# A two-block transformer kernel: local changes of order, of splits by halves, and of which engine sums squares

## The edit

It leaves what is computed alone. At the opening the filler matmuls of TensorE read a tile that VectorE fills with ones, instead of the identity matrix that is loaded, and are 16 instead of 10; the transposes of the second tile come in two parts around the first turn of the modulation; and the q tiles, turns and modulation chunks interleave in another order. The small vectors are loaded in two transfers. GpSimd scales a gain before it builds the rope tables instead of scaling the tables. In the normalizations behind the first, tile 1 is scaled in two halves with a semaphore each. ScalarE writes the high part ahead of the last feed-forward straight from PSUM and VectorE the low part, without the `FULL` tile between them. The convolution's first call takes 10 taps instead of 16. Some splits of weights move by a place. In the last stage VectorE sums the squares (`half_square`), no longer ScalarE. The semaphores of the layer norm become one counter. The core of the diff:

```diff
@@ -102,7 +102,8 @@
-    _heads += [(f"{_block}.{_k}", 0) for _head, _block, _k in MOD_AT if _head == _h] + [(_ahead[2 + _h], 0)]
+    _mods = [(f"{_block}.{_k}", 0) for _head, _block, _k in MOD_AT if _head == _h]
+    _heads += [(_ahead[2 + _h], 0)] + _mods if _h == NH - 1 else _mods + [(_ahead[2 + _h], 0)]
...
@@ -477,7 +485,7 @@
-            sp.dma_start(vt[:, :, :], a["vecs"]).then_inc(s["vec_in"], 16)
+            sp.dma_start(vt[:, 0, :], a["vecs"][:, 0, :]).then_inc(s["vec_in"], 16)
...
@@ -491,6 +499,7 @@
+            sp.dma_start(vt[:, 1:3, :], a["vecs"][:, 1:3, :]).then_inc(s["rest_in"], 16)
...
@@ -562,21 +571,23 @@
-            pool.wait_ge(s["rest_in"], 16)
-
-            for w, gat, factor in ((0, HD, float(HD) ** -0.5), (2, 0, 1.0)):
+            chain(pool.tensor_scalar(rope[:, 4, HD:2 * HD], rope[:, 4, HD:2 * HD], float(HD) ** -0.5, None, ALU.mult))
+            pool.wait_ge(s["rest_in"], 32)
+
+            for w, gat in ((0, HD), (2, 0)):
+                if w:
+                    pool.wait_ge(s["x0_lo"], KD - 1)
                 g_ = rope[:, 4, gat:gat + HD]
                 gsw = g_.rearrange("p (i two) -> p i two", two=2)[:, :, ::-1]
                 for t in range(TT):
                     pool.tensor_tensor(rope[:, w, t * HD:(t + 1) * HD], g_,
                                        consts[:, C_COS + t * HD:C_COS + (t + 1) * HD], ALU.mult)
-                    chain(pool.tensor_tensor(
+                    ins = pool.tensor_tensor(
                         rope[:, w + 1, t * HD:(t + 1) * HD].rearrange("p (i two) -> p i two", two=2), gsw,
                         consts[:, C_SIN + t * HD:C_SIN + (t + 1) * HD].rearrange("p (i two) -> p i two", two=2),
-                        ALU.mult))
-                if factor != 1.0:
-                    pool.tensor_scalar(rope[:, w:w + 2, :], rope[:, w:w + 2, :], factor, None, ALU.mult)\
-                        .then_inc(s["tables"], 1)
+                        ALU.mult)
+                ins.then_inc(s["tables"], 1)
+            pool.wait_ge(s["tables"], 2)
...
@@ -667,7 +678,9 @@
-            post(3)
+            for t in range(TT):
+                pool.wait_ge(s["e_ss"], t + 1)
+                power(fri[:, t:t + 1], s["f_ri"])
...
@@ -807,8 +820,11 @@
-                pe.wait_ge(s["xn_ready"], TT * n + t + 1)
-                for k in EDGE_ORDER:
+                for at, k in enumerate(EDGE_ORDER if n < 6 else range(KD)):
+                    if at == 0 and t:
+                        pe.wait_ge(s["xn_half"], EDGES[n] + 1)
+                    if at == (4 if t else 0):
+                        pe.wait_ge(s["xn_ready"], TT * n + t + 1)
...
@@ -912,28 +928,37 @@
+            pe.wait_ge(s["sct_zero"], 1)
+            for _ in range(16):
+                pe.matmul(tp[:, 3, 0:P], modrow[:, 0:P], modrow[:, 0:P], start=True, stop=True)
             pe.wait_ge(s["const_in"], 16)
-            for _ in range(10):
-                pe.matmul(tp[:, 3, 0:P], ident, ident, start=True, stop=True)
             x_transposes(0)
             pe.wait_ge(s["silu_c"], 1)
             first_mod(0)
-            x_transposes(1)
+            x_transposes(1, range(KD // 2))
             first_turn(0)
+            x_transposes(1, range(KD // 2, KD))
+            pe.wait_ge(s["xt_in"], 1)
+            q_tile(0, quarters[:1])
             pe.wait_ge(s["xt_in"], 2)
-            q_tile(0, quarters[:2])
+            q_tile(0, quarters[1:2])
             first_mod(1)
             pe.wait_ge(s["xt_act"], 2)
-            q_tile(0, quarters[2:])
+            q_tile(0, quarters[2:3])
             first_turn(1)
+            q_tile(0, quarters[3:])
             first_mod(2)
-            for k in range(1, KD - 1):
-                early_parts = 2 if k + 2 < KD else 1
-                q_tile(k, quarters[:early_parts])
+            for k in range(1, KD - 3):
+                q_tile(k, quarters[:1])
                 first_turn(k + 1)
-                q_tile(k, quarters[early_parts:])
-                if k + 2 < KD:
-                    first_mod(k + 2)
+                q_tile(k, quarters[1:])
+                first_mod(k + 2)
+            q_tile(KD - 3, quarters[:1])
+            first_turn(KD - 2)
+            first_mod(KD - 1)
+            q_tile(KD - 3, quarters[1:])
+            first_turn(KD - 1)
+            q_tile(KD - 2, quarters)
...
@@ -1102,8 +1128,8 @@
-                        if norm is not None and k % 2 == 0:
-                            x_ready(norm, k // 2)
+                        if norm is not None:
+                            pe.wait_ge(s["bx_lo"], 4 * EDGES[6] + (1, 3, 2, 4, 5, 7, 6, 8)[k])
...
@@ -1321,11 +1347,12 @@
-            x_ready(5, 1)
             for pair in range(H2 // 2):
+                if pair < 2:
+                    x_ready(5, pair)
                 if pair == 2:
                     chunk_ready(SPLIT["wout2"] + 1)
-                mixed(pair // 2, 0, [(pair % 2, 0), (pair % 2, 1)])
+                mixed(pair // 2, 0, [(0, pair % 2), (1, pair % 2)])
...
@@ -1481,11 +1508,11 @@
-            xt_copy(2)
             act.wait_ge(s["xt_in"], 1)
             act.wait_ge(s["affine1"], 1)
             act.activation(FULL[:, 0, :], acc[:, 0, 0:T], ACT.Identity, scale=gainA[:, 0, 0:1],
                            bias=modv[:, 0, 0:1]).then_inc(s["x0"], 1)
+            xt_copy(2)
...
@@ -1624,7 +1651,6 @@
-            splits_to(SPLIT["attnout0"] + 1)
...
@@ -1838,13 +1867,11 @@
-            def x6(k, t, sem):
-                act.activation(FULL[:, k, t * P:(t + 1) * P],
-                               acc[:, X_BANKS[6] + k // 2, (k % 2) * T + t * P:(k % 2) * T + (t + 1) * P],
-                               ACT.Identity, scale=vec("g_ffn2_pre_2", 1, k), bias=0.0).then_inc(s[sem], 1)
-
-            def x6_hi(b):
-                act.copy(xhi[:, 2 * b:2 * b + 2, :], FULL[:, 2 * b:2 * b + 2, :]).then_inc(s["bx_hi"], 1)
+            def x6_hi(k, t):
+                at = slice(t * P, (t + 1) * P)
+                return act.activation(xhi[:, k, at],
+                                      acc[:, X_BANKS[6] + k // 2, :].rearrange("p (k n) -> p k n", k=2)[:, k % 2, at],
+                                      ACT.Identity, scale=vec("g_ffn2_pre_2", 1, k), bias=0.0)
...
@@ -1853,20 +1880,18 @@
-            for k in EDGE_ORDER:
-                if k % 2 == 0:
-                    act.wait_ge(s["bt_act" if k < KD // 2 else "bt_dve"], 4 * EDGES[6] + k // 2 % 2 + 1)
-                x6(k, 0, "x6_act")
+            for b in range(4):
+                act.wait_ge(s["bt_act" if b < 2 else "bt_dve"], 4 * EDGES[6] + b % 2 + 1)
+                x6_hi(2 * b, 0)
+                x6_hi(2 * b + 1, 0).then_inc(s["bx_hi"], 1)
             proj_out(0)
-            for b in range(4):
-                if b < 2:
-                    act.wait_ge(s["bt_act"], 4 * EDGES[6] + 2 + b + 1)
-                    for k in (2 * b, 2 * b + 1):
-                        x6(k, 1, "x6_act")
-                    act.wait_ge(s["x6_act"], 8 + 2 * b + 2)
-                else:
-                    act.wait_ge(s["xf_dve"], 8 * EDGES[6] + 2 * (b - 2) + 2)
-                x6_hi(b)
+            for n, k in enumerate((0, 2, 1, 3, 4, 6, 5, 7)):
+
+                b = k // 2
+                act.wait_ge(s["bt_act" if b < 2 else "bt_dve"], 4 * EDGES[6] + 2 + b % 2 + 1)
+                if k % 2:
+                    act.wait_ge(s["bx_lo"], 4 * EDGES[6] + n - 1)
+                x6_hi(k, 1).then_inc(s["bx_hi"], 1)
...
@@ -1891,9 +1916,6 @@
-                    act.wait_ge(s["e_y"], j + 1)
-                    act.activation(MX[:, t, (j % 2) * 512:(j % 2 + 1) * 512], half(XN, j), ACT.Square,
-                                   scale=float(D) ** -0.5, accum_out=fss2[:, j:j + 1]).then_inc(s["f_ss"], 1)
...
@@ -1939,6 +1961,12 @@
+                if n and t:
+                    to, at = (edge_half(v, t, n, 0) for v in (XN, source))
+                    dve.tensor_scalar(to, at, ri[:, t:t + 1], None, ALU.mult).then_inc(s["xn_half"], 1)
+                    to, at = (edge_half(v, t, n, 1) for v in (XN, source))
+                    dve.tensor_scalar(to, at, ri[:, t:t + 1], None, ALU.mult).then_inc(s["xn_ready"], 1)
+                    return
...
@@ -1990,6 +2018,7 @@
+            dve.memset(modrow[:, 0:P], 1.0).then_inc(s["sct_zero"], 1)
...
@@ -2158,7 +2189,7 @@
-                    conv_taps(16)
+                    conv_taps(10)
...
@@ -2233,12 +2265,10 @@
-            splits_to(SPLIT["g2"] + 9)
             dve.wait_ge(s["c_sig"], 1)
             dve.tensor_tensor(bc[:, 1, :], bc[:, 1, :], XN[:, 0, :], ALU.mult).then_inc(s["c_row"], 1)
             pv_lo(NH - 1)
             mod_out("modB")
-            splits_to(SPLIT["attnout0"] + 1)
...
@@ -2569,24 +2599,21 @@
-            norm_tile(5, 1, "f_x", TT + 2)
-
-            def x6(b):
-                dve.wait_ge(s["bt_dve"], 4 * EDGES[6] + 2 + b - 1)
-                for k in (2 * b, 2 * b + 1):
```

(109 more changed lines are left out.)

## The program it belongs to

```python
def first_block(x, c, ctx, c_ctx, ...):
    sh1, sc1, g1, sh2, sc2, g2 = modulation(c, w_mod[i], b_mod[i])   # silu(c) @ w_mod, 6 parts
    ...
    hx = modulate(rms_norm(x, norm1_g[i]), sh1, sc1)                 # hc likewise from ctx
    qx, kx, vx, ux, gx = project(hx, w_in[i], q_norm_g[i], k_norm_g[i])
    qx = apply_rope(qx, cos, sin)
    kx = apply_rope(kx, cos, sin)
    kc, vc = context_kv(hc, w_in[i], k_norm_g[i])
    attn_x = block_attention(qx, concat([kc, kx]), concat([vc, vx]))
    mix_x = merge_branches(attn_x, ux, gx, ...)   # also a 31-tap convolution, layer norm, two gates
    x = x + g1 * mix_x
    hx2 = modulate(rms_norm(x, norm2_g[i]), sh2, sc2)
    x = x + g2 * conv_glu_ffn(hx2, ...)           # width 2816
    return rms_norm(x, final_g)

def second_block(x, p, ...):
    h = h + 0.5 * rms_norm_2(swiglu(rms_norm_2(h, g_ffn1_pre), ...), g_ffn1_post)
    ...                                           # stick-breaking and banded attention -> mixed
    h = h + rms_norm_2(mixed @ w_out[i], g_mix_post[i])
    f = swiglu(rms_norm_2(h, g_ffn2_pre[i]), w_ffn2_gate[i], w_ffn2_up[i], w_ffn2_down[i])
    h = h + 0.5 * rms_norm_2(f, g_ffn2_post[i])
    e = (p[i] @ w_ple_proj[i]) * jax.nn.sigmoid(h @ w_ple_gate[i])
    h = h + rms_norm_2(e, g_ple_post[i])
```

## The kernel as it stood

| | |
|---|---|
| median of three runs | 977.08 us (976.68 to 977.95) |
| the profiled execution, its own time | 976.94 us |
| span of its trace | 975.2 us |
| TensorE matmul (PE) busy | 955.5 us, 98% |
| VectorE (DVE) busy | 699.3 us, 72% |
| ScalarE (ACT) busy | 493.8 us, 51% |
| GpSimd (POOL) busy | 56.7 us, 6% |
| HBM read | 188.35 MB, 194 GB/s over the span |
| granted TensorE clock, mean | 0.998 |

### Its profile

The page is one execution under the profiler, slowest core; times in us unless marked ns, Lnnn a source line. Parts: engine busy times, 40 slices in busy tenths (PEclk is TensorE's granted clock), DMA queues, the critical chain, the costliest instruction groups (busy, mean ns, idle before and its releaser), DMA issues.

```text
span 975.2 us, 14358 instructions
## 1 busy us (share of the span) xinstructions
PE 955.5 (98%) x5632; PEld 817.9 (84%) x5632; DVE 699.3 (72%) x896; ACT 493.8 (51%) x657; POOL 56.7 (6%) x92
## 2 busy tenths in 40 slices
PE   7999999999999999999999999999999999999997
PEld 4697788788988888889888888898988888888885
DVE  2699998479879998758777763575556877775454
ACT  3565466664365555325444433248855644443343
POOL 0251000000000000010000000010101000000000
PEclk9999999999999999999999999999999999999999
DMA  9954254466475555952665555173422565555511
GB/s 378 397 215 170 93 221 162 160 242 247 161 294 207 212 184 193 345 174 110 268 240 202 179 208 193 67 287 138 186 92 87 195 224 206 175 207 185 207 44 44
DMA packets 27843, 190.13 MB, mean 195 GB/s; under 512 B 3120, under 2 KB 3376, under 8 KB 5776
## 3 DMA queue, kind: packets, MB, share of 16 engines
q1 hardware_dynamic: 26192, 184.23, 51.1%
q0 software_dynamic: 1456, 5.12, 1.7%
q10 hardware_dynamic: 144, 0.07, 0.0%
HBM read 188.35 MB, written 1.05 MB: 194 GB/s over the span
## 4 chain that ended last, share of the span: by engine, by line
PE 51%; DVE 2%; ACT 1%; issue 0%; POOL 0%; DVEq 0%; POOLq 0%; ACTq 0%
PE acc L1133 15%; PE acc L1136 8%; PE acc L687 6%; PE acc L689 6%; PE acc L688 6%; PE acc L690 1%; PE acc L692 1%; PE acc L691 1%; PE acc L1108 1%; PE acc L829 1%; PE acc L1117 0%; PE acc L1288 0%; PE acc L812 0%; DVE X L2443 0%; DVE XN L1937 0%
## 5 line engine op out<-in xcount | busy, mean ns | idle before, releaser
L1911 DVE TENSOR_TENSOR wlo<-raw,whi 128x2048 fp32r<-128x2048 f32 (+1 forms) x140 | 316.5, 2268 | 140.6 <-ACT whi L1413 140.6
L1413 ACT CAST whi<-raw 128x2048 fp32r<-128x2048 f32 (+1 forms) x144 | 270.5, 1889 | 140.3 <-PE acc L689 93.2
L1133 PE MATMUL acc<-x_parts,whi 128*128 128x512 f32 x960 | 301.6, 395 | 0.0
L1136 PEld LDWEIGHTS acc<-x_parts,wlo 128*128 128x128 f32 x960 | 180.3, 188 | 42.6
L1136 PE MATMUL acc<-x_parts,wlo 128*128 128x256 f32 x960 | 188.6, 278 | 0.0
L1133 PEld LDWEIGHTS acc<-x_parts,whi 128*128 128x128 f32 x960 | 146.1, 189 | 0.2 <-DVE wlo L1911 0.2
L687 PE MATMUL acc<-whi,h_hi 128*128 128x512 f32 x264 | 103.0, 390 | 0.0
L688 PE MATMUL acc<-wlo,h_hi 128*128 128x512 f32 x264 | 102.7, 389 | 0.0
L689 PE MATMUL acc<-whi,h_lo 128*128 128x512 f32 x264 | 102.7, 389 | 0.0
L690 PE MATMUL acc<-x_parts,whi 128*128 128x256 f32 x312 | 90.2, 289 | 0.0
L692 PE MATMUL acc<-x_parts,wlo 128*128 128x256 f32 x312 | 88.2, 283 | 0.0
(11 more groups left out here) (309 smaller groups left out, 1199.9 us busy)
## 6 DMA issues: line engine op xcount, KB each, us to landing
raw<-in_stream SPq DMA_DIRECT2D x164, 1024.0 KB, 4.8
early<-in_early SPq DMA_DIRECT2D x8, 1024.0 KB, 12.8
X<-in_x SPq DMA_DIRECT2D x2, 512.0 KB, 4.9
G<-in_ctx SPq DMA_DIRECT2D x1, 1024.0 KB, 20.4
bc<-in_g_ffn_post POOLq DMA_DIRECT2D x2, 512.0 KB, 4.4
MX<-in_bias POOLq DMA_DIRECT2D x1, 1024.0 KB, 8.3
out<-X SPq DMA_DIRECT2D x4, 256.0 KB, 2.0
bc<-in_c_row POOLq DMA_DIRECT2D x1, 512.0 KB, 3.8
```

The source lines that it names most:

```text
L1133: pe.matmul(acc[:, BANK[i + q] + o, :], w[0][:, k, o * P:(o + 1) * P], xs[:, k, :], start=(k == 0), stop=False)
L1136: mm = pe.matmul(acc[:, BANK[i + q] + o, T:2 * T], w[1][:, k, o * P:(o + 1) * P], xhi[:, k, :], start=False, stop=(k == KD - 1))
L1413: act.copy(of_split(whi[si_slot], si), of_split(raw[raw_slot], si)).then_inc(s["hi_done"], 1)
L1911: dve.tensor_tensor(of_split(wlo[slot], si), of_split(raw[raw_slot], si), of_split(whi[slot], si), ALU.subtract).then_inc(s["lo_done"], 1)
```

## Measured

Faster: a run takes 0.67% less time than it did.

| | before | changed |
|---|---|---|
| median of four runs | 977.08 us | 970.60 us (970.28 to 971.17) |
| ratio, 95% interval | | 0.9933 [0.992, 0.9945] |
| the profiled execution, its own time | 976.94 us | 970.28 us |
| span of its trace | 975.2 us | 968.5 us |
| TensorE matmul (PE) busy | 955.5 us | 956.6 us |

The change takes 6.5 us off, where 3.9 were forecast; the range ended at 970.8. TensorE's idle time in the span fell from 975.2 - 955.5 = 19.7 us to 968.5 - 956.6 = 11.9 us. The fillers account for 2.2 us more of busy time (6.64 against 4.43).

A forecast was written before the change was run, and what follows sets the result against it. TensorE was taken to bound the kernel, busy 955.5 of 975.2 us, so only its idle time could go. Terms 1.4 + 0.6 + 1.4 + 0.2 + 0.3 = 3.9 us took 977.1 to 973.2, range 970.8 to 976.4.

The forecast's parts named there:

- 0.2 net, as VectorE is nearly full around them: Middle of the kernel: the rope, tap and split moves together were to give 0.2 us net.
- The opening: Kernel start: fillers on a memset tile take about 1.4 us off; half transposes and new interleaving perhaps another 0.6.
- The three waits aimed at: Output projection 0.9 us, ahead of last feed-forward 0.8, scaled-tile transposes 0.7; halves and direct PSUM splits remove about 1.4.
- Gaps that close can reopen one step later: Caveat on all terms, each cut from an observed gap; given as reason for the range of 970.8 to 976.4 us.
- The end: Last stage: one VectorE pass replaces ScalarE's 0.63 us square and a GpSimd addition; product queues behind it; gives 0.3 us.
- The way to a slower end: Head stage and last feed-forward: VectorE falls behind with weight splits, TensorE waits for low parts; about 979 us; slower 0.08.

## Review

### Why the prediction was too small

The kernel took 970.6 us; the forecast was 973.2, with a range down to 970.8.

**The main cause** of the measured gain, and of its size beyond the forecast, is the move of six convolution taps out of VectorE's list ahead of the second kv split. Put back alone, with nothing else changed, these taps cost the changed kernel 2.56 us (973.16 us), out of 6.5 us in all. The forecast lumped them with the rope and split moves as "0.2 net, as VectorE is nearly full around them"; that step failed. That VectorE was nearly full was right, and was the reason for the gain, not against it: TensorE stood behind that list. VectorE's work from its first q norm to the low part that TensorE waits for takes 25 us, six taps of 0.4 us are 2.4 us of it, and TensorE got all of that back. The later calls take fixed numbers of taps, so the six came at the end, in the attention heads, and TensorE has no new wait there.

**The opening**, forecast at 1.4 us for earlier fillers and 0.6 us for the new order, leads by 2.65 us at the first product of the u stage (44.93 instead of 47.58 us) in the changed kernel's trace. The six other traces with this opening lead by 1.9 to 2.6 us there, so the 2.0 us were no bad size for that place. The step that failed is that they would come off the end by themselves. Alone in the kernel before, the new opening brought 0.8 us (976.38 us against 977.15, with an interval that just includes none), since the rest of its lead ran into that same list. The taps alone brought 1.4 us (975.5 us against 976.94), and in the changed kernel the lead up to 96 us is 4.1 us. Apart the two make 2.2 us. Two steps that share a limit do not add, and the forecast added them. The earlier fillers by themselves are worth 0.9 us by the medians and 1.7 by the traces, from a run with the old fillers put back; the 1.4 forecast lies between, and the size is not settled.

**The three waits aimed at** were 0.9 us at the attention output projection, 0.8 us ahead of the last feed-forward and 0.7 us at the transposes of scaled tiles, 2.4 us in all, of which 1.4 was forecast. With the loads and splits around the projection put back the kernel took 971.94 us, with the tile ahead of the last feed-forward put back 972.08 us; each trace has a step of 1.06 us at its place. The scale in halves was not tested alone; the traces show 0.2 to 0.3 us at each of four tiles. So these waits went whole and a little more, where little over half was forecast.

**Waits left out.** TensorE's waits before the change included two more:

```profile
PE acc L687 <- issue: 0.8, 1, 0.8
...
PE acc L687 <- DVE wlo L1911: 0.6, 1, 0.6
```

They are the 0.8 us ahead of the second output projection and the 0.6 us at the kv products. The change acted on both, and the sum had neither as a wait to be taken; the first gave 0.8 us with the new order of products (a step of 0.8 us comes back in the trace of the run that put that order back, with other things), the second is the one that the taps removed.

**"Gaps that close can reopen one step later"** held once: the half split of 1.2 us moved behind the normalization made a new wait of 1.2 us, and the lead fell by 1.1 us between 449 and 458 us. With that one move put back, the kernel gained 1.1 us at that matmul in the trace; in the median 0.6, not beyond its noise.

**The end**, where VectorE takes over ScalarE's square and GpSimd's addition, was forecast at 0.3 us and gave 0.0: 2.52 us from the gate product to the last addition before, 2.53 after. The addition of 0.30 us went, but GpSimd's power took 0.93 us instead of 0.56, and it now runs while VectorE multiplies. That the product would queue behind the pass was seen, its effect on GpSimd was not.

**The way to a slower end** (VectorE falls behind with smaller operations, about 979 us) did not come: VectorE has 3.3 us more to do in the whole kernel, but the waits for low parts fell. It was near in another form: with the new load order, the old split order, and the taps and the products of the second output projection as before, the kernel took 979.2 us.

In sum, the changed kernel's trace gives up to 47 us 2.65 against 2.0 us forecast; from there to the last feed-forward 4.0 against 1.6; the end 0.0 against 0.3.

### What to carry to other kernels

The length of a wait can understate what the busy engine in front of it costs once something upstream gets faster: a wait of 0.6 us hid taps worth 1.4 us alone and 2.6 us behind an earlier opening. Ask of each early gain which engine's unbroken list it runs into next, and price a move out of that list by the work moved (2.4 us here) as well as by the wait shown. The order of loads and the order in which the slots come free are one decision: new loads with old splits cost 4.8 us at one place, where putting both back cost 1.06. And subtract the starts of the same matmuls in two traces; that gives every gain and loss its place, where the whole time moves by less than its noise. The opening of one trace is not that of the next, so small leads there want more than one trace.

### What the runs showed of the hardware

- A GpSimd power on a 128x1 operand takes 0.56 us when VectorE is idle, as in the three kernels that keep the old end, and 0.93 us in the seven traces with the new end (the changed kernel among them), where VectorE multiplies two tiles in SBUF at that time; it ends 0.4 us behind VectorE's product. In the kernel before, a GpSimd product of 128x128 that took 0.41 us at 43.38 us took 2.46 us at 49.02 us, beside a low-part split of 2.50 us. The Trainium skill states on the page "SBUF — State Buffer", in the section "Who interferes with whom", that a VectorE instruction with two SBUF inputs contends with a GpSimd instruction that reads SBUF; these traces agree.
- After a wait of 3.2 us, TensorE's granted clock stood at 0.50, the 1.2 GHz level, from 215.7 to 218.4 us, where a pair of matmuls took 1.22 us; a like pair at 219.24 us, with the clock at 1.00 again, took 0.63 us. This added 1.4 us to the wait. Waits of up to 1.8 us in the other runs were followed by no such loss. The Trainium skill's page "TensorE: Matmul & The Clock Gate", section "What's actually happening", says that the throttled state is the default and that activity releases it; this trace agrees.
- The opening varies between runs. ScalarE's first square, which needs the first tile of x, starts between 4.59 and 5.28 us in these traces. In four of the traces with the new opening TensorE waited 0.7 to 0.8 us for the first modulation weights, and in the changed kernel's own trace it did not; those four reach the u stage 0.4 to 0.7 us later than it. Differences of less than about 0.7 us in one trace of an opening are within that.
